# A fourth probability buffer, joined score pieces in every second unit, and a lower pace value

**Trace summary.** How to read it: one execution, slowest core, us unless ns; L and a number is a source line. 1 busy time by engine, 2 the same in 40 slices (tenths; PEclk the granted TensorE clock), 3 DMA queues, 4 the chain that set the end, 5 groups by cost and what they waited for, 6 DMA issues and landing times.

```text
span 790.0 us, 16447 instructions; the slowest of 8 cores (787.0 to 790.0 us)
## 1 busy us (share of the span) xinstructions
PE 759.6 (96%) x5900; PEld 404.5 (51%) x5900; DVE 385.3 (49%) x855; ACT 440.4 (56%) x807; POOL 129.4 (16%) x159
## 2 busy tenths in 40 slices
PE   4899999999999999999999999999999999999996
PEld 1445555455565555655655665556544444444442
DVE  3666666322563736648466563656522222222344
ACT  3455454387777777777877787767422222222443
POOL 1100000100000101002010010001133332322564
PEclk9999999999999999999999999999999999999999
DMA  8964340451000001001010001001494222120596
GB/s 179 252 178 156 109 124 18 69 79 29 15 2 2 15 15 22 8 2 29 1 29 2 15 16 28 2 2 28 74 200 73 31 30 33 33 38 0 188 314 244
DMA packets 18849, 52.96 MB, mean 67 GB/s; under 512 B 2737, under 2 KB 3121, under 8 KB 18514
## 3 DMA queue, kind: packets, MB, share of 16 engines
q0 software_dynamic: 8064, 17.31, 14.3%
q1 hardware_dynamic: 10562, 34.34, 13.9%
q10 hardware_dynamic: 144, 0.26, 0.1%
HBM read 60.81 MB, written 8.39 MB: 88 GB/s over the span
## 4 chain that ended last, share of the span: by engine, by line
PE 93%; DVE 3%; issue 2%; ACT 1%; DMA 0%; DVEq 0%; POOL 0%; SPq 0%; ACTq 0%; POOLq 0%
PE psum L1040 15%; PE psum L999 15%; PE psum L1084 14%; PE psum L934 10%; PE psum L979 10%; PE psum L925 8%; PE psum L1118 7%; PE psum L1101 7%; PE psum L1023 4%; PE psum L913 2%; ACT arena L1175 1%; DVE arena L1322 1%; DVE arena L1256 1%; PE psum L1035 0%; PE psum L901 0%
## 5 line engine op out<-in xcount | busy, mean ns | idle before, releaser
L1160 ACT ACTIVATE arena<-psum 128x256 bf16<-128x256 f32 (+2 forms) x504 | 281.0, 651 | 84.4 <-PE psum L979 59.6
L999 PE MATMUL psum<-arena 128*128 128x130 bf16 x2176 | 150.3, 220 | 0.9 <-DVE arena L1381 0.8
L999 PEld LDWEIGHTS psum<-arena 128*128 128x128 bf16 x2176 | 129.6, 98 | 32.2 <-issue 19.3
L1040 PE MATMUL psum<-arena 128*128 128x512 bf16 x512 | 135.1, 381 | 3.8 <-DVE arena L1322 2.5
L1084 PE MATMUL psum<-arena 128*128 128x512 bf16 x512 | 115.9, 379 | 0.0
L1196 ACT ACTIVATE arena<-psum,arena 128x512 f32<-128x512 f32 x64 | 44.1, 689 | 120.3 <-PE psum L1084 120.3
L979 PE MATMUL psum<-arena 64*128 64x512 bf16 (+3 forms) x640 | 96.7, 351 | 2.1 <-issue 0.9
L1467 DVE SCALAR_TENSOR_TENSOR arena<-arena,psum 128x512 f32<-128x512 f32 x64 | 43.8, 687 | 112.0 <-PE psum L1101 112.0
L934 PE MATMUL psum<-arena 128*128 128x512 bf16 x384 | 91.2, 379 | 0.7 <-DVE arena L1322 0.7
L1084 PEld LDWEIGHTS psum<-arena 128*128 128x128 bf16 x512 | 50.0, 98 | 60.0
L1040 PEld LDWEIGHTS psum<-arena 128*128 128x128 bf16 x512 | 42.0, 97 | 60.7 <-issue 30.6
(11 more groups left out here) (93 smaller groups left out, 638.4 us busy)
## 6 DMA issues: line engine op xcount, KB each, us to landing
arena<-x_perm SPq DMA_DIRECT2D x48, 512.0 KB, 5.8
arena<-w_chunk POOLq DMA_DIRECT2D x42, 256.0 KB, 5.5
out_own<-arena SPq DMA_DIRECT2D x15, 512.0 KB, 4.2
arena<-w_y POOLq DMA_DIRECT2D x8, 256.0 KB, 6.8
arena<-wo_r POOLq DMA_DIRECT2D x1, 2048.0 KB, 22.3
arena<-w_wide POOLq DMA_DIRECT2D x4, 256.0 KB, 10.1
arena<-w_wide POOLq DMA_DIRECT2D x1, 1024.0 KB, 9.9
arena<-gpost SPq DMA_DIRECT2D x1, 512.0 KB, 5.9
```

What stands on the lines that cost most here:

```text
L999: mm = engine.matmul(acc, lhsT=PT[n % NPT][:, 2 * kd + m, cb * 128:(cb + 1) * 128], rhs=V[:, kd * 16 + j, h, :], start=(opened.get(bk) != ...
L1040: mm = engine.matmul(bank(bk), lhsT=ring[w % NR][:, k, :], rhs=hTo[:, k, S_ORDER[t] * 512:(S_ORDER[t] + 1) * 512], start=(k == 0), stop=(k ...
L1160: ins = engine.activation(out=PT[n % NPT][:, a0:a1, c0 * 128:c1 * 128], in_=psum[:, a0:a1, c0 * 128:c1 * 128], func=AF.Exp, bias=bias, sca ...
```

**Starting point.**

- time, median of 3: 792.7 us (792.54 to 850.91)
- the profiled execution's own time: 791.51 us
- its span (slowest core): 790.0 us
- spans of the cores: 787.0 to 790.0 us
- TensorE matmul busy: 759.6 us, 96%
- ScalarE busy: 440.4 us, 56%
- VectorE busy: 385.3 us, 49%
- GpSimd busy: 129.4 us, 16%
- chain that ended last, TensorE's share: 93%

**Computes.**

```python
h = rms_norm(x, g_pre)
q, k, v, z_a, cb, cc, cx, z_c, ga, gc = split(h @ w_in)
# 4 heads, two softmax maps of 64 wide each, causal, with ALiBi slopes
a = softmax(s[0]) - lam * softmax(s[1])
o = rms_norm(a @ v, subln_gain) * (1 - lam_init)
y_attn = (o * silu(z_a)) @ w_attn_o
u = causal_depthwise_conv(cc * cx, conv_w)          # width 3
y_conv = ((cb * u) * silu(z_c)) @ w_conv_o
y = sigmoid(ga + b_a) * y_attn + sigmoid(gc + b_c) * y_conv
return x + rms_norm(y @ w_out, g_post)
```

**Change tried.** The number of probability buffers goes from 3 to 4; the fourth lies in the 4 KB called `spare_off`, which hold a buffer of x before the attention and an output buffer after it. `whole` now holds for every second unit and not for every fourth, beside the masked ones. `PACE`, the lead of the side work over the attention up to which `deal` puts side work ahead of the products, goes from 0.3 to 0.05.

```diff
-NPT = 3
+NPT = 4
...
-PACE = 0.3
+PACE = 0.05
...
-WHOLE_OF = (1, 4)
+WHOLE_OF = (1, 2)
...
-        pt_off = take(NPT * 4 * K)
-        PT = [reg(pt_off + i * 4 * K, 4 * K, BF16).rearrange("p (a q) -> p a q", a=4) for i in range(NPT)]
+        pt_off = take(12 * K)
...
         spare_off = take(4 * K)
+        PT = [reg(a, 4 * K, BF16).rearrange("p (a q) -> p a q", a=4) for a in (pt_off, pt_off + 4 * K, pt_off + 8 * K, spare_off)[:NPT]]
```

**Predicted.** TensorE was taken to bound the attention stage. About 24 units at 0.20 us save 4.8 us, so 792.7 - 4.8 = 787.9 us, taken as 788.5 for pieces already together; range 784.5 to 793 us.

**Outcome.** Run time stayed within half a per cent, down by 0.3%.

The changed kernel takes 789.73 us (median of 7 runs, 788.86 to 790.26), the kernel before 792.54 us (7 runs): a ratio of 0.997 with a 95% interval of 0.9957 to 0.9982, so 2.4 us less (1.4 to 3.4). The ratio leaves out one run of the kernel before that took 850.91 us in the chip's slow state, so it is not quite the ratio of the two medians. The profiled execution took 788.86 us, with a span of 787.3 us (790.0 before). TensorE's busy time went from 759.6 to 756.5 us.

A forecast was written before the change was run, and what follows sets the result against it.

The forecast's parts named there:

- What bounds the stage: Attention stage, 430 to 530 us: TensorE sets the time, busy 99.14 of 100 us, while ScalarE is busy 75.81.
- The price of a visit: Score matmuls on TensorE: entering and leaving cost about 0.1 us each; two visits made into one save 0.20 us.
- The count: Attention units: of 96 unmasked, a quarter are joined before and half after, so about 24 change, saving 4.8 us.
- those already together by chance: Score pieces on TensorE: some may already stand together, taking part of the saving away; 788.5 us taken instead of 787.9.
- those for the bank of the side work: TensorE's side matmuls: the lower pace sends them later; bank waits are small, 2.5 us for the largest group, counted as nothing.
- The fourth buffer: Attention: by itself it releases little; products may lag a unit more, giving TensorE filling while a pair awaits exponentials; no size.
- The way to the other side: End of attention: held-back side work meets one bank, ScalarE stands, bank waits reach some 10 us; about 795 us.

**Why the prediction was right, and where its sum was too large.**

The cause of the gain is 24 spared visits to the scores on TensorE, worth 0.20 us each, and the fourth buffer that lets TensorE collect them: with the 24 new pairs taken apart and all else as in the change, the kernel took 794.92 us in place of 789.73. A visit is an unbroken run of score matmuls; the scores use 64 rows of the array and everything around them 128. The prediction had the visits, with their size, and missed that the buffer is a condition for most of the gain. It named 788.5 us, and the kernel took 789.73.

**What bounds the stage.** The forecast said that TensorE sets the time of the attention stage. That held: TensorE was busy 99.14 of 100 us before and 99.27 after in the same stretch, at a granted clock of 1.00 (the 2.4 GHz level).

**The price of a visit.** The forecast priced joining two score pieces at 0.20 us, from the start times around a lone piece (0.32 us), a joined pair (0.54 us) and a side matmul before a visit (0.33 against 0.23 us). It held. With the change kept and only the 24 new pairs taken apart on TensorE the kernel took 794.92 us in place of 789.73; against the kernel before, that is 1.0034 in place of 0.997, or 5.1 us, where 24 x 0.20 = 4.8 us was forecast. TensorE's waits did not grow in that run, so this is not a cost of waiting. The Trainium skill, page "TensorEngine Tiling (Array Packing)", section "Key Properties", says that a change of tiling mode drains TensorE, without a time. The trace fits this with about 0.1 us more on the way in and 0.1 us on the way out, but does not show what the engine does in that time.

**The count.** 24 units were forecast, less those already together by chance, for which the forecast took off 0.6 us. With 72 of 144 units joined by rule the order before had 215 visits and not 216, so one unit stood together by chance; with 96 the order after had 191 and not 192, so again one did. The net count is 24, and the 0.6 us were not needed.

**What the sum left out.** It held one term of saving and counted nothing for waits, those for the bank of the side work by name. The time moved by 2.4 us (1.4 to 3.4) where the forecast had 4.2. So the mis-sized term is TensorE's waits: all starts that came late, those that the profile lists and the shorter ones, add up to 13.0 us of the attention stage before and 15.0 us after (an estimate, mean of six cores). With -4.8 us of visits that is -2.8 us, and the stage went from 401.95 to 398.92 us, -3.0. The growth is in waits for VectorE (6.4 to 8.2 us) and not for ScalarE's exponentials (3.2 to 2.7). At least part of it goes with the pairs: with buffer and pace changed but no new pairs the late starts were 13.6 us, and with the pairs taken apart 14.1 us. The same two terms, 0.20 us for each visit and the late starts counted in the trace, come near the other runs too: -4.8 + 7.0 us where the stage grew by 1.9 us with the pairs alone, and -0.8 + 0.6 where it fell by 0.2 us with buffer and pace alone.

**What was luck.** The sum has no price for the fourth buffer, so it would have given the same 788 us for the pairs alone, and that kernel took 794.34 us, outside the range. That the forecast came out rests on the buffer being part of the change. The range, 784.5 to 793 us, also held no gain at all; what tested the mechanism is the run with the pairs taken apart.

**The fourth buffer.** The forecast said that by itself it releases little, and that it gives TensorE filling while a pair waits. The first held, though buffers were no small part of ScalarE's standing (23.3 of 82.9 us). The second is borne out by TensorE's late starts, which were 17.4 us with the pairs and three buffers and 15.0 with four, but its weight was missed. Buffer and pace without the new pairs changed nothing (ratio 1.0005, interval 0.9995 to 1.0015). The pairs without the buffer kept about a third of the gain (0.9991, 0.9982 to 1.0, where the whole change has 0.997), and with the old pace as well they made the kernel slower (1.0021, 1.0012 to 1.0031). Pairs and buffer with the old pace gave the whole gain (0.9971, 0.996 to 0.9982). In ScalarE's waits the two cancel: it stood 82.9 us before exponentials in the kernel before, 93.2 with the pairs alone, 68.0 with buffer and pace alone, and 81.7 with all of the change.

**The way to the other side.** The forecast named bank waits of some 10 us and a standing ScalarE, for 795 us. The change did not get there, but two neighbours did. The pairs alone took 794.34 us, with late starts behind VectorE, which reads out the side bank and accumulators, grown from 6.4 to 13.2 us. With every unit joined the kernel took 812.41 us: ScalarE's waits for scores were 114.3 us (81.7 with the change), TensorE's named waits 26.6 us (6.4), and products began to wait for exponentials. My own extrapolation for that run, 784.5 us, took the short waits to grow in proportion to the pairs; they did not.

**What stays open.** With the pairs taken apart the stage was 1.6 us longer than in the kernel before, at the same 215 visits. Over six cores 1.1 us of this are longer waits (14.1 against 13.0 us). So the order dealt for pairs costs something beyond them, or does not suit lone pieces; no run separates the two. With the pairs and three buffers the lower pace took the late starts from 20.0 to 17.4 us, and those behind VectorE from 13.2 to 9.2; why was not traced, nor was why VectorE comes later when pieces are joined.

**What to carry to other kernels.**

Where TensorE is full, look for time inside its busy share: changes between matmuls of 64 and 128 rows can be priced from start to start in a timeline, and counted in the order of instructions. Before joining pieces, ask what the other engines did while they were apart, and whether there is a buffer to cover that: here the join paid in full only with one more buffer, and joining all units turned -0.3% into +2.5%. When several constants are changed together, try the pairs of them, since the buffer (with the pace) and the join were each worth nothing or less alone.

**What was not expected of the hardware.**

Waits of TensorE of 0.1 to 0.3 us need not appear as idle time in the profile. In the rows of this document a matmul's record mostly runs 0.06 to 0.17 us past the start of the next row, so a late start uses up this overlap first: sixteen products that usually take 0.92 us until the next start took 1.23 us with no wait listed, and their record was as long as ever. Over the attention stage of one core these come by estimate to 4.9 us before, 7.1 us with the change and 21.0 us with every unit joined.
